# Attention outputs of a hybrid encoder step: two copies on ScalarE and the sum on GpSimd, in place of one copy on ScalarE and the sum on VectorE

### Which function is being tuned?

```python
def blk(args):
    qi, Fi, i = args
    s = jnp.einsum('bqhd,bkhd->bhqk', qi, k, preferred_element_type=jnp.float32) * sc
    s = s + (Fi[:, :, :, None] - Ft[:, :, None, :])
    s = jnp.where(kpos[None, :] <= qpos[:, None], s, -jnp.inf)
    pr = jax.nn.softmax(s, axis=-1)
    return jnp.einsum('bhqk,bkhd->bqhd', pr.astype(v.dtype), v)
...
def merge(x, attn, ag, pool, pg, gate, w_out):
    z = jnp.concatenate([attn * jax.nn.silu(ag), pool * jax.nn.silu(pg)], axis=-1)
    return x + gate[:, None, :] * (z @ w_out)
```

### What was edited?

After an output's values are complete, ScalarE copies both halves out of PSUM, the low one into `tmp` and the main one into `att`, and each copy counts on `o_free`; TensorE may use the PSUM buffer again when both are done. GpSimd adds `tmp` to `att` in SBUF and counts `out_ok`. ScalarE's copy still waits for `out_ok` of the output two before. `Plan` loses the kind `add`, and `out` costs twice as much in it.

```diff
-    PRIORITY = {..., "DVE": ("low", "add", "score", "den", "w_low")}
+    PRIORITY = {..., "DVE": ("low", "score", "den", "w_low")}
...
         if kind == "value":
-            return max(at("low", x.i), at("add", x.out.i - O_RING) if x.first else 0, self.arrived(x, x.c))
+            return max(at("low", x.i), at("out", x.out.i - O_RING) if x.first else 0, self.arrived(x, x.c))
...
         if kind == "out":
-            return max(at("value", x.last_unit.i), at("add", x.i - O_RING))
+            return at("value", x.last_unit.i)
...
+        if kind == "out":
+            return 2 * (75 + 83 * x.width // 100), 170
...
                     if x.first and x.out.i >= O_RING:
-                        pe.wait_ge(out_ok, x.out.i - O_RING + 1)
+                        pe.wait_ge(o_free, 2 * (x.out.i - O_RING + 1))
...
                     act.wait_ge(val_ok, x.last_unit.i + 1)
                     if x.i >= O_RING:
                         act.wait_ge(out_ok, x.i - O_RING + 1)
-                    act.activation(tmp[main, b, 0:x.width], ops[b][low, 0:x.width], ACT.Copy).then_inc(low_out, 1)
+                    act.activation(tmp[main, b, 0:x.width], ops[b][low, 0:x.width], ACT.Copy).then_inc(o_free, 1)
+                    if st.pair >= 1:
+                        act.wait_ge(g_lo, gates(x) - NS + 1)
+                    act.activation(att[main, x.cols], ops[b][main, 0:x.width], ACT.Copy).then_inc(o_free, 1)
...
-                elif kind == "add":
-                    b = x.i % O_RING
-                    main, _ = halves(e)
-                    dve.wait_ge(low_out, x.i + 1)
-                    if st.pair >= 1:
-                        dve.wait_ge(g_lo, gates(x) - NS + 1)
-                    dve.tensor_tensor(att[main, x.cols], ops[b][main, 0:x.width], tmp[main, b, 0:x.width],
-                                      ALU.add).then_inc(out_ok, 1)
...
         def _(pool):
+            def add(out):
+                main, _ = halves(out.step.e)
+                done = NS * (out.step.pair if out.step.e == 0 else 0) + (gates(out) if out.step.e == 1 else 0)
+                if done >= 1:
+                    pool.wait_ge(g_lo, done)
+                if out.i >= 1:
+                    pool.wait_ge(out_ok, out.i)
+                if out.step.e == 1:
+                    pool.wait_ge(g_mul, gates(out) + 1)
+                pool.wait_ge(o_free, 2 * (out.i + 1))
+                pool.tensor_tensor(att[main, out.cols], att[main, out.cols], tmp[main, out.i % O_RING, 0:out.width],
+                                   ALU.add).then_inc(out_ok, 1)
+
             for out in OUTS:
                 if out.step.e == 0:
+                    add(out)
                     continue
...
                 pool.wait_ge(rb_in[n % 2], 48 * (n // 2 + 1))
                 pool.tensor_tensor(a, a, r, ALU.mult).then_inc(g_mul, 1)
+                add(out)
                 pool.wait_ge(out_ok, out.i + 1)
-                pool.wait_ge(g_mul, n + 1)
```

More of the change, by code:

```diff
@@ L1142 @@
 class Plan:
-    PRIORITY = {"PE": ("turn", "score", "value"), "ACT": ("out", "high", "exp", "w_high"), "DVE": ("low", "add", "score", "den", "w_low")}
+    PRIORITY = {"PE": ("turn", "score", "value"), "ACT": ("out", "high", "exp", "w_high"), "DVE": ("low", "score", "den", "w_low")}
     def __init__(self):
@@ L1151, in __init__ @@
         self.short = False
-        self.tables = {"turn": UNITS, "value": UNITS, "high": UNITS, "low": UNITS, "out": OUTS, "add": OUTS, "exp": PIECES, "den": STEPS,
+        self.tables = {"turn": UNITS, "value": UNITS, "high": UNITS, "low": UNITS, "out": OUTS, "exp": PIECES, "den": STEPS,
                        "w_high": W_OUT, "w_low": W_OUT}
@@ L1175, in ready @@
         if kind == "out":
-            return max(at("value", x.last_unit.i), at("add", x.i - O_RING))
+            return at("value", x.last_unit.i)
         if kind == "low":
             return at("high", x.i)
-        if kind == "add":
-            return at("out", x.i)
         if kind == "w_high":
@@ L1193, in cost @@
             return 24 + 6 * x.n // 7 + mask + (80 if self.short else 0), 200
-        if kind in ("high", "out"):
-            return 75 + 83 * (x.n if kind == "high" else x.width) // 100, 170
+        if kind == "high":
+            return 75 + 83 * x.n // 100, 170
+        if kind == "out":
+            return 2 * (75 + 83 * x.width // 100), 170
         if kind == "exp":
@@ L1201, in cost @@
             return 300, 130
-        return (165 if kind == "score" and x.last else 65) + 207 * (x.width if kind == "add" else x.n) // 200, 130
+        return (165 if kind == "score" and x.last else 65) + 207 * x.n // 200, 130
     def run(self):
@@ L1282, in stage_finish @@
         v_in = [s.sem(f"v_in{e}") for e in range(2)]
-        names = ("s_full", "s_free", "row_ok", "exp_ok", "t_full", "hi_ok", "lo_ok", "val_ok", "low_out", "out_ok",
+        names = ("s_full", "s_free", "row_ok", "exp_ok", "t_full", "hi_ok", "lo_ok", "val_ok", "o_free", "out_ok",
                  "den_sum", "rec_ok", "g_mul", "g_hi", "g_z", "g_lo")
-        (s_full, s_free, row_ok, exp_ok, t_full, hi_ok, lo_ok, val_ok, low_out, out_ok,
+        (s_full, s_free, row_ok, exp_ok, t_full, hi_ok, lo_ok, val_ok, o_free, out_ok,
          den_sum, rec_ok, g_mul, g_hi, g_z, g_lo) = (s.sem(n) for n in names)
@@ L1653, in _ @@
         def _(pool):
+            def add(out):
[10 more added lines that the diff above has]
+                                   ALU.add).then_inc(out_ok, 1)
             for out in OUTS:
                 if out.step.e == 0:
+                    add(out)
                     continue
-                pair, cols = out.step.pair, out.cols
+                cols = out.cols
                 n = gates(out)
```

### What did one profiled run look like?

How to read it: one execution, slowest core, us unless ns; L and a number is a source line. 1 busy time by engine, 2 the same in 40 slices (tenths; PEclk the granted TensorE clock), 3 DMA queues, 4 the chain that set the end, 5 groups by cost and what they waited for, 6 DMA issues and landing times. The chain is left out here.

```text
span 1312.5 us, 19345 instructions
## 1 busy us (share of the span) xinstructions
PE 1265.6 (96%) x7007; PEld 1038.7 (79%) x7007; DVE 712.4 (54%) x1965; ACT 564.3 (43%) x1158; POOL 180.5 (14%) x193
## 2 busy tenths in 40 slices
PE   7899999999999999999969999999999998999997
PEld 1669988888888888888848777877877876788885
DVE  0636631344456221110029999999999989544444
ACT  2536531221121212111128887887878878111111
POOL 1223310100100010100000031122104105100000
PEclk9899999999999999999979999999999999999999
DMA  9636444221221443432148849968786986766662
GB/s 367 244 121 190 157 142 140 77 89 42 67 88 43 135 145 125 140 117 83 49 135 162 117 77 169 129 116 147 85 149 116 128 169 158 208 204 193 192 193 64
DMA packets 163836, 179.51 MB, mean 137 GB/s; under 512 B 35361, under 2 KB 125013, under 8 KB 159974
## 3 DMA queue, kind: packets, MB, share of 16 engines
q1 hardware_dynamic: 158478, 160.42, 49.5%
q10 hardware_dynamic: 5264, 17.86, 4.2%
HBM read 111.55 MB, written 66.69 MB: 136 GB/s over the span
## 5 line engine op out<-in xcount | busy, mean ns | idle before, releaser
L597 PE MATMUL prj_acc<-prj_hhi,til_whi 128*128 128x512 f32 (+1 forms) x800 | 286.4, 358 | 0.0
L598 PE MATMUL prj_acc<-prj_hhi,til_wlo 128*128 128x512 f32 (+1 forms) x800 | 284.2, 355 | 0.0
L599 PE MATMUL prj_acc<-prj_hlo,til_whi 128*128 128x512 f32 (+1 forms) x800 | 284.2, 355 | 0.0
L1588 DVE TENSOR_SCALAR_CACHE_REDUCE att_wts<-att_sps 128x512 f32<-128x512 f32 (+4 forms) x328 | 186.3, 596 | 105.3 <-PE att_sps L1475 99.9
L1598 DVE TENSOR_TENSOR att_wlo<-att_tps,att_whi 128x512 fp32r<-128x512 f32 (+1 forms) x336 | 183.1, 583 | 20.8 <-ACT att_whi L1551 20.1
L1551 ACT ACTIVATE att_whi<-att_tps 128x512 fp32r<-128x512 f32 (+1 forms) x336 | 161.5, 515 | 57.7 <-PE att_tps L1488 25.4
L1545 ACT ACTIVATE att_wts<-att_wts,att_nm 128x1024 f32<-128x1024 f32 (+8 forms) x200 | 175.2, 880 | 20.4 <-DVE att_nm L1593 18.6
L1488 PE MATMUL att_tps<-keep_ident,att_wts 128*128 128x128 f32 x1088 | 159.0, 277 | 9.8 <-DVE att_wlo L1598 7.7
L599 PEld LDWEIGHTS prj_acc<-prj_hlo,til_whi 128*128 128x128 f32 x800 | 150.8, 188 | 21.3
L597 PEld LDWEIGHTS prj_acc<-prj_hhi,til_whi 128*128 128x128 f32 x800 | 150.8, 188 | 21.0
L598 PEld LDWEIGHTS prj_acc<-prj_hhi,til_wlo 128*128 128x128 f32 x800 | 150.8, 188 | 20.8
(11 more groups left out here) (181 smaller groups left out, 1857.0 us busy)
## 6 DMA issues: line engine op xcount, KB each, us to landing
til_wraw<-in_w_in SPq DMA_DIRECT2D x20, 512.0 KB, 4.3
scratch_v<-val_vs SPq DMA_DIRECT2D x17, 512.0 KB, 4.7
val_xt<-in_x_prompt ACTq DMA_DIRECT2D x16, 512.0 KB, 4.4
ini_al<-in_w_ada SPq DMA_DIRECT2D x8, 1024.0 KB, 15.8
zin_zh<-scratch_z SPq DMA_DIRECT2D x16, 512.0 KB, 4.3
zin_zl<-scratch_z SPq DMA_DIRECT2D x16, 512.0 KB, 5.8
zin_xr<-in_x_prompt SPq DMA_DIRECT2D x16, 512.0 KB, 5.4
out_y_prompt<-zin_o ACTq DMA_DIRECT2D x16, 512.0 KB, 2.7
```

Of the source, the lines that this page charges most:

```text
L597: pe.matmul(out, w[0][:, k, :], hhi[:, k, cs], start=(k == 0), stop=False)
L598: pe.matmul(out, w[1][:, k, :], hhi[:, k, cs], start=False, stop=False)
L599: mm = pe.matmul(out, w[0][:, k, :], hlo[:, k, cs], start=False, stop=(k == KT - 1))
L1588: dve.tensor_scalar(weights(st, x.row, x.w0, x.n), sps[x.i % S_RING][0:x.m, 0:x.n], 1.0, None, ALU.mult, ALU.max, accum_out=top[0:x.m, e, ...
```

### How long did it take before?

| | before |
|---|---|
| median of 3 runs | 1312.25 us (1311.39 to 1313.6) |
| profiled execution, its own time | 1314.26 us |
| profiled execution, span | 1312.5 us |
| TensorE matmul busy | 1265.6 us (96%) |
| VectorE busy | 712.4 us (54%) |
| ScalarE busy | 564.3 us (43%) |
| GpSimd busy | 180.5 us (14%) |
| mean granted TensorE clock | 0.983 |

### Did it help?

The edit cost 4.9% of the run time.

The changed kernel takes 1376.09 us (median of four runs, 1373.41 to 1378.33) against 1311.82 us: a ratio of 1.0493, 95% interval 1.0473 to 1.0512. It is 64.3 us slower.

The account below looks back on a forecast made before the run. TensorE was taken to set the pace from 700 to 1050 us. Waits of 44 + 12, buffering -10, restarts +9 and VectorE's relief -3 gave 52 us more: 1364 us predicted, range 1336 to 1386.

Parts of the forecast that it names:

- long waits: ScalarE's decode copy after an odd head waits for that head's last sum: three times, about 15 us each, 44 us.
- short ones: ScalarE's copy of an odd head's group 1 waits for its first output's sum: four times, some 12 us in all.
- The place of the waits: ScalarE's copies at an odd head's group 1 and the next head's decode output wait for GpSimd's sum two outputs before.
- Their sizes: Waits of ScalarE's copies read from the trace before: 5.8, 17.5 and 12 us named; 44 long plus 12 short in all.
- Why the reciprocals are late: For odd heads, GpSimd waits for broadcast reciprocals before multiplying and adding; the trace shows them late, with no reason given.
- "Minus 10" for buffering: Buffers absorb perhaps 2 us of each long wait and 1 us of each short one: minus 10 us.
- "Plus 9" for the restarts: TensorE restarts at half clock after each long stop, some 3 us each: plus 9 us.
- "Minus 3" for VectorE's relief: Taking about 0.7 us of VectorE work off each of 40 outputs returns little, some 3 us, as TensorE sets the pace.
- second copies: ScalarE's second copy of each output, about 0.6 us each, fits into its free time.

### Why was the prediction right in its main cause, and where it missed?

The main cause of the measured outcome is the wait of ScalarE's copy for GpSimd's sum of two outputs before, and of GpSimd for the reciprocals that come by transfer and stand ahead of that sum in its program. With four buffers in place of two for the copied half, and nothing else different, 48.0 of the 64.3 us came back (1376.09 to 1328.05 us). With that wait alone put into the kernel before, VectorE still making the sums, it took 1367.63 us, 56.6 us more. The 56.6 us and the 17.0 us that stay with four buffers are together more than 64.3: they overlap, and neither is an exact share.

The prediction added 44 us of long waits and 12 of short ones, took off 10 for work that is buffered, added 9 for restarts at the lower clock, and took off 3 for VectorE's relief.

- *The place of the waits* was right: four at an odd head's third output (its query group 1) and three at the second output (decode) of the head after it, all seven seen and no eighth.
- *Their sizes* were wrong. Forecast were three of about 15 us (44) and four of some 3 (12), 56 us; measured 24.9 and 26.1 us, 51.0 us. That the sums are near is luck: errors of 19 and 14 us stand against each other. The step that failed reads both times from the trace before, as if the change moved neither. The first short wait was 13.53 us and not 5.8, because VectorE's list with the sums taken out makes the reciprocals of head 0's last step 8.9 us later; the loads behind them follow as late, and the first gate multiply goes from 769.79 to 777.23 us. With the wait alone put in and the old lists kept, this wait was 5.11 us. The first long wait was 8.02 us and not 17.5, because the first short wait delays ScalarE by more than the transfers: ScalarE was ready for that copy 18.5 us later than before (806.9 to 825.4), the gate multiply of the reciprocals started 8.8 us later (821.71 to 830.54). With the old lists, too, the three long waits came to 25.0 us.
- *Why the reciprocals are late* was left open. With gate and reciprocals issued ahead of the next head's query and key loads, the way from issue to the multiply shrank from 19.4 to 5.4 us, the three waits at the decode outputs vanished, and the kernel took 1356.81 us, 19.3 us less: the long loads stood ahead of them. This agrees with the Trainium skill, DMA: Bandwidth & Descriptors, section Queues, rings and completion order, by which each transfer engine takes a ring's descriptors in ring order.
- *"Minus 10" for buffering* failed. TensorE's idle time grew by 50.8 us beside 51.0 us of waits, and with the wait alone put in by 40.7 beside 43.6. At the first wait it ran on for about 2 us and stood 13.6; that ScalarE and VectorE have to refill the same buffers afterwards is the likely reason, but was not tested.
- *"Plus 9" for the restarts* was the right mechanism and too small. After the first wait the granted clock was 0.50 up to about 785 us. TensorE's busy time for the same matmuls grew by 12.5 us, and with the wait alone put in by 15.7.
- *"Minus 3" for VectorE's relief* failed in sign. With the waits removed by four buffers the kernel was still 17.0 us slower than before; TensorE then waited 2.9 us for the next head's keys, and its clock fell once. Putting the denominators first in VectorE's priorities, which reorders all three engines' lists, took the 17.0 to 6.0 us (1316.45 us): more than half of it goes with the order of the lists, not with the work. VectorE's load did fall, from 46.6 to 43.3 busy us of 50 in that kernel, and nothing was gained by it. That the late denominators are the part of the order that costs is argued from the transfers behind them, not isolated. The old lists instead, with the same four buffers, left 11.1 us; there VectorE waited 44.0 us for ScalarE's high parts, 17.4 before, ScalarE now having two copies of 0.59 us in front of them. The prediction had these second copies fit into ScalarE's free time. Whether the last 6 us are these copies stays open; GpSimd's sums and the rest of the order are the other candidates.

With the wait alone put in, the first three kinds of term stand by themselves: 43.6 us of waits, 2.9 taken up by buffered work, 15.7 for the lower clock, 56.4 in all, where the prediction has 56, 10 and 9, 55 in all. The total is near because the errors cancel.

GpSimd's sum is slower than VectorE's, 1.28 against 0.68 us for the same 64 by 512 elements. The Trainium skill, GPSIMD Engine Reference, section 4.1 Engine selection, has it about twice as slow for elementwise operations with two inputs, and the trace agrees. But that is not the main cost: the wait alone cost 56.6 us with VectorE making the sums. With the sum ahead of the reciprocals in GpSimd's program, two buffers kept, the waits at group 1 of the odd heads vanished; the kernel still took 1349.86 us, because the next head's sums stood behind the previous pair's last gate, which waited 20.03 us for its transfer.

### What carries over to other kernels?

Before work moves to an engine with free time, read what that engine waits for in its program: GpSimd was 14% busy here, and its program stood more than 20 us at a time at a transfer that the moved sum had no need of. An in-order engine hands its waits on to whoever waits for it. Two buffers are a reach of two outputs; two more removed the wait, with GpSimd's sum no faster. And taking a kind of work out of a scheduler's list reorders the rest: here a reciprocal of 0.18 us came 8.9 us later and the next loads with it, and another order of the same work gave back 8 to 11 us.

### What did the runs show of the hardware?

An issue can stand long on SyncE's queue, and all that follows in its program stands with it. The store of the decode queries' reciprocals, 0.2 KB, stood 8.11 us before and 14.46 us after, behind the next head's loads, against 0.4 us for the store just ahead of it; the first head's store of this kind took 1.76 and 2.08 us. What in the queue it stands for was not isolated. TensorE's granted clock, 1.00 while it worked up to the first wait, was 0.70 in the 5 us from 770 us, in which it did nothing, and 0.50 in the next 5; in the wait of 8 us it was 0.51 on average in the 5 us from 830 us, and still 0.50 in the 5 us after them, in which the engine was fully busy again.
